# Two DMA queues at the start of a decoder layer on eight cores: the first x tiles and the columns issued by ScalarE

## The edit

The loads of x1a, of the table `cols` and of x2a leave SyncE's list and become the first three things that ScalarE does, before it loads its activation table. SyncE's list begins with the two chunks of piece 0; the rest of it is the same, in the same order. `own(1)` is slot 1 of the x tiles, which lies in `m.y[:, 0]`.

```diff
-                load_x(1, 0)
-                sp.dma_start(m.cols[:, :], d["cols"]).then_inc(s.cols_in, 16)
                 load_chunk(0)
                 load_chunk(1)
-                load_x(2, 0)
                 load_half(0, 1)
                 load_x(0, 0)
                 load_x(1, 1)
...
+                first_half = slice(0, D // 2)
+                act.dma_start(m.y[:, 0, first_half], d["x"][1][:, first_half]).then_inc(s.x_in[1][0], 16)
+                act.dma_start(m.cols[:, :], d["cols"]).then_inc(s.cols_in, 16)
+                act.dma_start(m.y[:, 1, first_half], d["x"][2][:, first_half]).then_inc(s.x_in[2][0], 16)
                 act.preload_act_table_set(ACT_SET)
                 act.wait_ge(s.cols_in, 16)
                 high_x("x1a", own(1))
```

## What the kernel has to compute

```python
def hybrid_mixer(xn, mem_n, w_in, ...):
    proj = xn @ w_in
    q_a, k_a, v_a, c_h, c_b, c_c, q_m = jnp.split(proj, SPLIT_POINTS, axis=-1)
    ...
    attn_out = sliding_window_attention(q_a, k_a, v_a, attn_sinks)
    conv_out = short_gated_conv(c_h, c_b, c_c, conv_w, conv_b)
    mem_out = memory_cross_attention(q_m, mem_n, w_mem_kv, mem_q_norm, mem_k_norm)
    merged = jnp.concatenate([rms_norm(attn_out, out_norm_attn),
                              rms_norm(conv_out, out_norm_conv),
                              rms_norm(mem_out, out_norm_mem)], axis=-1)
    return merged @ w_out

    ...
        x = x + hybrid_mixer(rms_norm(x, norm_mix[l]), rms_norm(mem, norm_mem[l]), w_in[l], ...)
        x = x + swiglu_ffn(rms_norm(x, norm_ffn[l]), w_gate[l], w_up[l], w_down[l])
```

## Baseline

| what | us |
|---|---|
| time, median of 3 runs (302.27, 303.93, 338.86) | 303.93 |
| the profiled execution's own time | 302.0 |
| its span, slowest core (all cores 299.5 to 300.1) | 300.1 |
| TensorE busy in it | 295.4 (98%) |
| VectorE busy / ScalarE busy | 246.9 / 199.2 |

### Profiler output for the unedited kernel

The page is one execution under the profiler, slowest core; times in us unless marked ns, Lnnn a source line. Parts: engine busy times, 40 slices in busy tenths (PEclk is TensorE's granted clock), DMA queues, the critical chain, the costliest instruction groups (busy, mean ns, idle before and its releaser), DMA issues.

```text
span 300.1 us, 5170 instructions; the slowest of 8 cores (299.5 to 300.1 us)
## 1 busy us (share of the span) xinstructions
PE 295.4 (98%) x1988; PEld 263.7 (88%) x1988; DVE 246.9 (82%) x362; ACT 199.2 (66%) x346; POOL 24.0 (8%) x68
## 2 busy tenths in 40 slices
PE   8999999999999999999999999999999999999995
PEld 8688887899777888999999999999999999999994
DVE  1578885999788498899997798979989797979994
ACT  3489988896997968797536647272846565664630
POOL 1000052023212220300000000000000000000000
PEclk9999999999999999999999999999999999999999
DMA  5999993574006269744467493929385765740003
GB/s 101 346 361 328 355 332 143 166 239 156 3 1 205 76 189 280 234 142 122 159 177 246 122 272 97 280 92 261 140 247 175 218 203 170 251 143 0 0 2 140
DMA packets 9096, 53.84 MB, mean 179 GB/s; under 512 B 1136, under 2 KB 1136, under 8 KB 3312
## 3 DMA queue, kind: packets, MB, share of 16 engines
q1 hardware_dynamic: 9072, 53.51, 57.6%
HBM read 52.46 MB, written 1.05 MB: 178 GB/s over the span
## 4 chain that ended last, share of the span: by engine, by line
PE 95%; DMA 3%; SPq 1%; DVE 0%; issue 0%
PE bank L218 28%; PE bank L219 27%; PE bank L220 27%; DMA x_then_y<-in_x 3%; PE bank L530 2%; PE bank L692 2%; PE bank L703 2%; PE bank L580 2%; PE bank L562 2%; PE bank L573 2%; PE bank L717 1%; PE bank L730 1%; PE bank L744 0%; SPq L484 0%; DVE x_then_y L1697 0%; PE bank L657 0%
## 5 line engine op out<-in xcount | busy, mean ns | idle before, releaser
L218 PE MATMUL bank<-y_normed_high,weights_high 128*128 128x256 f32 x288 | 80.9, 281 | 0.0
L219 PE MATMUL bank<-y_normed_low,weights_high 128*128 128x256 f32 x288 | 80.9, 281 | 0.0
L220 PE MATMUL bank<-y_normed_high,weights_low 128*128 128x256 f32 x288 | 80.9, 281 | 0.0
L1436 DVE TENSOR_TENSOR weights_low<-weights_raw,weights_high 128x2048 fp32r<-128x2048 f32 (+1 forms) x33 | 70.6, 2140 | 6.8 <-ACT weights_high L1046 6.7
L1046 ACT ACTIVATE weights_high<-weights_raw 128x2048 fp32r<-128x2048 f32 (+1 forms) x33 | 58.9, 1792 | 1.4 <-PE bank L220 1.4
L218 PEld LDWEIGHTS bank<-y_normed_high,weights_high 128*128 128x128 f32 x288 | 54.2, 188 | 0.9 <-DVE weights_low L1436 0.2
L219 PEld LDWEIGHTS bank<-y_normed_low,weights_high 128*128 128x128 f32 x288 | 54.3, 188 | 0.7
L220 PEld LDWEIGHTS bank<-y_normed_high,weights_low 128*128 128x128 f32 x288 | 54.3, 188 | 0.0
L1243 ACT ACTIVATE gate_and_up<-bank 128x256 f32<-128x256 f32 x18 | 6.9, 384 | 46.9 <-PE bank L220 46.9
L1685 DVE TENSOR_TENSOR w_sums_low<-w_sums,w_sums_high 128x2048 fp32r<-128x2048 f32 (+2 forms) x10 | 20.8, 2078 | 9.4 <-ACT w_sums_high L1268 9.4
L1436 DVE TENSOR_TENSOR weights_low<-weights_raw_more,weights_high 128x2048 fp32r<-128x2048 f32 x10 | 22.9, 2286 | 0.0
(11 more groups left out here) (262 smaller groups left out, 689.1 us busy)
## 6 DMA issues: line engine op xcount, KB each, us to landing
weights_raw<-in_pieces SPq DMA_DIRECT2D x34, 1024.0 KB, 10.5
weights_raw_more<-in_pieces SPq DMA_DIRECT2D x10, 1024.0 KB, 10.4
weights_raw<-in_pieces SPq DMA_DIRECT2D x3, 512.0 KB, 10.6
mask<-in_masks SPq DMA_DIRECT2D x1, 1536.0 KB, 16.7
x_then_y<-in_x SPq DMA_DIRECT2D x4, 256.0 KB, 8.4
mem_rows<-in_mem SPq DMA_DIRECT2D x2, 512.0 KB, 15.5
out<-x_then_y SPq DMA_DIRECT2D x4, 256.0 KB, 2.1
weights_raw<-in_pieces SPq DMA_DIRECT2D x2, 256.0 KB, 6.8
```

The source lines that it names most:

```text
L218: pe.matmul(out, sh, mh, start=start, stop=False)
L219: pe.matmul(out, sh, ml, start=False, stop=False)
L220: return pe.matmul(out, sl, mh, start=False, stop=stop)
L1436: dve.tensor_tensor(raw_and(m.wl, i)[1], rows, rounded, ALU.subtract).then_inc(s.low_ready, 1)
```

## Timing with the edit

| what | before | changed kernel |
|---|---|---|
| time, median of 4 runs, us | 303.34 | 307.45 (307.23 to 307.55) |
| the profiled execution's own time, us | 302.0 | 307.46 |
| its span, slowest core, us | 300.1 | 305.6 |
| spans of all cores, us | 299.5 to 300.1 | 302.4 to 305.6 |
| TensorE busy in it, us | 295.4 | 296.4 |

What follows compares the result with a forecast made beforehand. TensorE, 95% of the chain of waits, was taken as the bound, so only its start counted: 0.9 us won, less a third of a microsecond for sharing, 0.6 us net, giving 303.3 us, range 301.6 to 304.9.

Steps and rivals of the forecast that it cites:

- x1a now shares the DMA engines with chunk 0: At the kernel's head: x1a lands later and pushes warm-up and first real product back, a third of a microsecond lost.
- x2a and chunk 0 would come earlier: Loads at the head: both issued 0.9 us earlier, chunk 0 there by 7.5 us, x2a at 9.7, winning 0.9 us.
- The rival: At the head: x1a and columns get half the engines, land 2 to 3 us late, about 305.5 us; no separate chance given.
- Nothing in the records could reach 6 us either way: Whole kernel: no gain or loss as large as 6 us; chance of within 2% 0.97.
- The issue times: Heads of both queues: both begin at about 0.8 us, x2a is issued as third item at about 1.7.
- ScalarE's three issues cost nothing: ScalarE's start: three issues of about 0.4 us before its table load, which ends near 3.4, before x1a's turn at 4.21.
- what happens until TensorE runs without gaps passes to the end one for one: From x2a's turn at 10.63 us on: only what comes before it changes the time; all behind shifts by as much.
- what caps the gain: Head of the kernel: 14 warm-up products run 5.08 to 8.96 us whenever weights come, then three passes take TensorE to 9.7.
- x2a would be there at its turn: At x2a's turn: it is here at 9.7 us and can be turned at once, against 10.63 before.

## Looking back

### Why the prediction was wrong

The prediction was 303.3 us, range 301.6 to 304.9, a gain of 0.6; measured were 307.45, a loss of 1.65% (interval 1.39 to 1.9%) or about 5 us.

**The main cause.** The first half of x tile 1 ("x1a") opens the kernel: behind 7 warm-up products TensorE turns it, runs 14 more behind it, and only then starts the projection. Before the change it was the first transfer on the DMA engines and was turned at 4.20 to 4.32 us on all eight cores. With the weights' chunks starting beside it, it was turned at 6.35 to 9.53 us. Holding the weights back until it had landed, on the very queue that the change gave it, brought it back to 4.15 to 4.42 us. Exchanging the two queues left it late (5.5 to 8.4), and so did one single queue with chunk 0 ahead of it (6.9 to 8.8, 4.05 us on the time, where the change cost 4.83 on the same chip). With the weights behind it and only x2a beside it, it was turned at 4.3 to 5.2 us on six cores and at 6.45 and 8.53 on two. So the cause is that other transfers, the weights' chunks above all, went out with x1a or ahead of it and no longer behind it; neither ScalarE's queue nor a second queue is needed for it. On the slowest core x1a's turn moved by 5.0 us, the stretch from there to the first product grew by 1.2 us, since TensorE had gone idle, and the stretch to x2a's turn shrank by 0.3: together 5.9 us, and its span grew by 5.9.

**The step that failed: "x1a now shares the DMA engines with chunk 0 ... I take a third of a microsecond for that".** It was worth 2.2 to 5.3 us. No working was given for the third of a microsecond. The DMA engines are slow and uneven in this stretch: packets of 2 KB take 84 ns at the median, but single ones take 0.5 to 1.8 us, and a core gets 4 to 299 GB/s in the stretches of 1 us between 2 and 6 us. A transfer has landed when the last of its 16 parts is in. On core 5 x1a's first part was in at 3.00 us and its last at 3.62 before, and at 5.07 and 9.11 in the changed kernel. Before, x1a's 128 packets were most of the 138 to 184 of 2 KB that a core had started by 4 us; in the changed kernel a core had started 102 to 197 packets of any size by then, most of them the weights'. A row of the trace of before said that this stretch is slow: 133 GB/s at 5 to 6 us with the engines counted busy (1.05), against 367 at 8 to 9. x2a's own 7.95 us for 256 KB from issue to use was another sign; x1a had needed 3.4. The prediction read it as a wait to be shortened, not as what a transfer costs that isn't first.

**A second step failed: x2a and chunk 0 would come earlier.** The prediction had chunk 0 there by 7.5 us and x2a, issued 0.9 us earlier, at 9.7. Chunk 0 landed at 6.0 to 8.7 us, no earlier than the 6.1 to 8.5 of before. x2a landed at 10.6 to 12.4 us, later than the 7.9 to 10.6 of before, behind an x1a in its queue that was late itself. There was also little to win by it. Before the change TensorE waited for x2a on one core of eight, for 0.32 us:

```profile
10.63 0.66 PE L530 MATMUL bank<-ident,x_then_y 128*128 128x128 f32 x4 [0.32 <-DMA x_then_y<-in_x]
```

**The rival was the right one and priced too low.** That x1a and the columns get half of the engines and land 2 to 3 us late was priced at 305.5 us. x1a was up to 5.3 us late, and a term was left out: on the slowest core TensorE idled from 4.4 to 9.2 us, its granted clock was 0.50 (1.2 of 2.4 GHz) from 8 to 14 us, and the 14 warm-up products took 5.44 us, not 3.88. With the idle time filled by more warm-up products they took 3.29 us with x1a just as late. "Nothing in the records could reach 6 us either way" left little room as well: one core's span grew by 5.9 us.

**What held.** The issue times (chunk 0 at 0.80, x2a at 1.71), and that ScalarE's three issues cost nothing: the table load ended at 3.47, long ahead of x1a. And that what happens until TensorE runs without gaps passes to the end one for one: it did on six cores (on core 5 x2a's turn moved by 5.9 us and the span by 5.9, on core 3 by 2.5 and 2.9), but on cores 2 and 7 only 3.5 of 5.1 and 5.4 us arrived, as waits behind that point vanished. The chain of the code (x1a, 14 warm-up products, chunk 0) was named as what caps the gain; the same chain passed on the loss. That x2a would be there at its turn came true on each core by luck: x2a was later than before, and its turn was later still.

The Trainium skill, page "DMA: Bandwidth & Descriptors", section "Issuing engines are not separate DMA queues", says that transfers issued by different engines run on the same 16 DMA engines and interleave, and that issuing from several saves only the sequencer's time. The trace agrees: with the two queues exchanged x1a was late all the same. Here the sequencer's time saved was 0.9 us for chunk 0, and the order lost cost about 5.

### What to carry to other kernels

The transfer that the first computation waits for should go out first and with nothing beside it; a second queue is not a way to have two transfers first. Before moving loads at a kernel's head, look at the DMA share beside GB/s in stretches of 1 us: busy engines with a third of the later rate mean that one more transfer ahead can cost microseconds, and not its bytes over the mean bandwidth. And a late start costs more if TensorE has gone idle ahead of it, since the work behind runs at half pace for a while (5.44 us here, and 3.29 without the idle time). Compare all cores: a delay at the head reached the end in full on six of eight, and not on the two that had later waits to absorb it.

### What the runs showed of the hardware

- At the start of a kernel on 8 cores the DMA engines are slow and uneven: 2 KB packets take 84 ns at the median, but single ones up to 1.8 us, and a core gets 4 to 299 GB/s in the stretches of 1 us between 2 and 6 us. In the kernel before, four cores passed 350 GB/s at 8 us and the others at 10 us or later. With the weights held back, slow packets (up to 1.6 us) showed before 4 us on x2a too, with no weights in flight on that core. What causes it (the memory, the eight cores starting together, or the loading of descriptors) was not tried.
- Which transfer is first matters, and so does what it is: as the first transfer of the only queue, 256 KB of x took 2.8 to 3.4 us from issue to landing and 256 KB of weights, on another chip, 4.7 to 7.2.
- The delay differs from core to core in one execution: x1a landed at 6.2 to 9.4 us in the changed kernel, where undisturbed it was 3.55 to 4.19.
- TensorE starts at half pace though the profile's clock column says 1.00: 0.24 us for an instruction of the first warm-up products, 0.12 later. In the kernel before, the full pace came at 4.7 to 7.3 us.
